# Who computes the remainders of the delta layer's weight tiles, and when: GpSimd at the end of a tile, or VectorE in the middle of the next

**Profile.** The page is one execution under the profiler, slowest core; times in us unless marked ns, Lnnn a source line. Parts: engine busy times, 40 slices in busy tenths (PEclk is TensorE's granted clock), DMA queues, the critical chain, the costliest instruction groups (busy, mean ns, idle before and its releaser), DMA issues.

```text
span 1448.5 us, 25678 instructions
## 1 busy us (share of the span) xinstructions
PE 1345.2 (93%) x9981; PEld 988.6 (68%) x9981; DVE 809.4 (56%) x2210; ACT 682.6 (47%) x1757; POOL 286.9 (20%) x206
## 2 busy tenths in 40 slices
PE   5999999999999997798989989989899899899998
PEld 4866666666544445687877878878688788785543
DVE  6245454454444326767587576675866666754243
ACT  6165454554545324255465463654554636544121
POOL 8211011110011133313132041221320412200000
PEclk9999999999999998899999999999999999999999
DMA  5100010010211211011020100110101111026121
GB/s 181 44 29 30 15 45 30 27 62 30 101 45 59 71 60 46 29 46 30 19 71 30 46 29 31 45 45 31 59 30 46 30 31 60 1 75 232 29 73 73
DMA packets 19416, 74.81 MB, mean 52 GB/s; under 512 B 3040, under 2 KB 3296, under 8 KB 17760
## 3 DMA queue, kind: packets, MB, share of 16 engines
q1 hardware_dynamic: 19296, 73.18, 15.0%
HBM read 61.04 MB, written 12.12 MB: 51 GB/s over the span
## 4 chain that ended last, share of the span: by engine, by line
PE 79%; DVE 14%; ACT 3%; DMA 2%; issue 2%; POOL 1%; SPq 0%; DVEq 0%
PE bank L1723 18%; PE bank L1619 16%; PE bank L1691 8%; PE bank L1763 4%; DVE arena L1351 4%; PE bank L1646 4%; PE bank L1738 3%; PE bank L1672 3%; PE bank L1657 3%; DVE arena L1391 2%; PE bank L1895 2%; PE bank L1909 2%; PE bank L1820 2%; PE bank L1912 2%; PE bank L1846 2%; PE bank L1794 2%
## 5 line engine op out<-in xcount | busy, mean ns | idle before, releaser
L1723 PE MATMUL bank<-hn_hi,w_hi 128*128 128x512 f32 x512 | 227.5, 444 | 0.0
L1723 PE MATMUL bank<-hn_hi,w_lo 128*128 128x512 f32 x512 | 206.0, 402 | 0.0
L1723 PE MATMUL bank<-hn_lo,w_hi 128*128 128x512 f32 x512 | 205.2, 401 | 0.0
L1619 PE MATMUL bank<-hn_hi,w_hi 128*128 128x512 f32 x320 | 139.7, 437 | 0.5 <-ACT arena L986 0.3
L1619 PE MATMUL bank<-hn_hi,w_lo 128*128 128x512 f32 x320 | 125.7, 393 | 0.0
L1619 PE MATMUL bank<-hn_lo,w_hi 128*128 128x512 f32 x320 | 125.6, 392 | 0.0
L916 POOL TENSOR_TENSOR w_lo<-arena,w_hi 128x1024 fp32r<-128x1024 f32 x30 | 74.9, 2497 | 243.0 <-ACT w_hi L1080 243.0
L1691 PE MATMUL bank<-arena 128*128 128x512 f32 x256 | 120.1, 600 | 0.0
L1723 PEld LDWEIGHTS bank<-hn_hi,w_lo 128*128 128x128 f32 x512 | 99.1, 194 | 22.9
L1723 PEld LDWEIGHTS bank<-hn_hi,w_hi 128*128 128x128 f32 x512 | 100.0, 195 | 16.8 <-ACT arena L1049 0.4
L1723 PEld LDWEIGHTS bank<-hn_lo,w_hi 128*128 128x128 f32 x512 | 100.1, 195 | 12.5
(11 more groups left out here) (231 smaller groups left out, 2683.4 us busy)
## 6 DMA issues: line engine op xcount, KB each, us to landing
arena<-in_w SPq DMA_DIRECT2D x52, 512.0 KB, 3.6
arena<-in_x SPq DMA_DIRECT2D x16, 512.0 KB, 4.7
arena<-gc_scratch SPq DMA_DIRECT2D x8, 1024.0 KB, 4.6
x_scratch<-arena SPq DMA_DIRECT2D x8, 512.0 KB, 2.6
arena<-x_scratch SPq DMA_DIRECT2D x8, 512.0 KB, 3.6
out<-arena SPq DMA_DIRECT2D x8, 512.0 KB, 2.6
oT_scratch<-arena SPq DMA_DIRECT2D x7, 512.0 KB, 5.3
arena<-oT_scratch SPq DMA_DIRECT2D x7, 512.0 KB, 8.0
```

What stands on the lines that cost most here:

```text
L1619: ins = te.matmul(bank[r % 2][:], wp[:, tile % 2, k], hp[:, k, hf * HALF:(hf + 1) * HALF], start=(k == 0 and m == 0), stop=(k == KT - 1 an ...
L1723: ins = te.matmul(b[:], wp[:, t % 2, k], hp[:, k, hf * HALF:(hf + 1) * HALF], start=(k == 0 and m == 0), stop=(k == KT - 1 and m == 2))
```

**Timings so far.**

| What | Before |
|---|---|
| Time, median of 3 runs | 1453.98 us (1452.45 to 1454.67) |
| Profiled execution, its own time | 1450.24 us |
| Its span | 1448.5 us |
| TensorE matmuls, busy | 1345.2 us (93%) |
| VectorE, busy | 809.4 us (56%) |
| ScalarE, busy | 682.6 us (47%) |
| GpSimd, busy | 286.9 us (20%) |
| Chain that ended last, by engine | PE 79%, DVE 14%, ACT 3%, DMA 2%, issue 2%, POOL 1% |
| Remainders on GpSimd (L916) | 30, mean 2497 ns, 74.9 us |

**Computes.**

```python
def deltanet_mixer(hn, w_in, conv_w, a_log, dt_bias, out_norm, w_out):
    proj = hn @ w_in                                   # q, k, v, gate, beta and decay inputs
    qkv = jax.nn.silu(short_conv_centred(proj[..., :n_qkv], conv_w))
    ...
    g = -jnp.exp(a_log) * jax.nn.softplus(a + dt_bias)
    o_fwd = gated_delta_chunked(q, k, v, g[:, :, 0], beta[:, :, 0])
    o_bwd = flip(gated_delta_chunked(flip(q), flip(k), flip(v), flip(g[:, :, 1]), flip(beta[:, :, 1])))
    o = o_fwd + o_bwd
    o = o * lax.rsqrt(jnp.mean(o * o, axis=-1, keepdims=True) + EPS) * out_norm
    return (o.reshape(b, s, B_VW) * jax.nn.silu(gate)) @ w_out
```

**Modification.** The event `ws` no longer has a part on GpSimd. A new event `wrest` of tile t+1 stands in the middle of tile t, after its first half of the tokens; there VectorE computes the remainder. ScalarE's part and the load queue's part of `ws` stay where they were, at the end of the tile. The remainders of tiles 0 and 1 stay with GpSimd.

```diff
                     ev.append(e)
                     if e[2:] == (1, KT - 1) and e[1] + 2 < NTILES:
                         ev.append(("ws", e[1] + 2))
+                    if e[2:] == (0, KT - 1) and 1 <= e[1] and e[1] + 1 < NTILES:
+                        ev.append(("wrest", e[1] + 1))
                 del stream[:n]
...
             for e in EV:
-                if e[0] == "ws":
-                    t = e[1]
-                    pool.wait_ge(w_rounded, t + 1)
-                    gp.tensor_tensor(w_lo[:, t % 2], ring1[:, t % 2], w_hi[:, t % 2].bitcast(F32), ALU.subtract).then_inc(w_split, 1)
-                elif e[0] == "etm":
+                if e[0] == "etm":
...
                         ve.scalar_tensor_tensor(dst, src, tap, dst, ALU.mult, ALU.add).then_inc(conv_done, 1)
+                elif e[0] == "wrest":
+                    t = e[1]
+                    dve.wait_ge(w_rounded, t + 1)
+                    ve.tensor_tensor(w_lo[:, t % 2], ring1[:, t % 2], w_hi[:, t % 2].bitcast(F32), ALU.subtract).then_inc(w_split, 1)
                 elif e[0] == "rec":
```

**Effect.** Run time went up by 1.7%.

The changed kernel took 1479.11 us (median of 4 runs, 1478.44 to 1479.95), the kernel before 1454.18 us (4 runs, 1452.45 to 1454.67). The ratio is 1.0173, with a 95% interval of 1.0158 to 1.0188: about 25 us slower.

The account below looks back on a forecast made before the run. The prediction took TensorE, busy 93% of the span, to set the time. It added 25 us for the late exponent load and subtracted 5 us for freed VectorE: 1454 + 25 - 5 = 1474 us, range 1456 to 1494.

Parts of the forecast that it names:

- The load lands late, and the tables with it: Load queue and VectorE: exponents land 4.3 to 7.8 us after leaving behind the remainder, tables 4.5 to 8 us late.
- The share that gets through: Per head, 3.5 us of the tables' lateness reaches the kernel's time: 7 x 3.5 = 25 us.
- The path to TensorE: Late tables delay GpSimd's masks, ScalarE's exponentials and recurrence steps, for which TensorE already waits 13.1 us in 7 heads.
- The 5 us given for a freed VectorE: VectorE: at most 54 us of GpSimd hold-ups removed against 38 us of added subtractions, mostly off the path; 5 us gain.
- The sum: Whole kernel: 1454 us plus 25 us for the late load minus 5 us for freed VectorE gives 1474 us.

Follow-up runs that it names:

- the tables 3.25 us after the taps: The kernel before, its load queue also waiting for TensorE's end of the next tile's first half before each weight load: 1456.48 us, ratio 1.0005.
- at 5.67 us: The changed kernel with the exponent load put ahead of the weight load in the 7 places behind the late wait: 1463.99 us, ratio 1.0065.

**Why the prediction was right, and where it was off.**

The prediction was 1474 us, range 1456 to 1494; 1479.11 us was measured. The main cause of the 25 us is the load queue. It waits in order; the wait for the remainder of a weight tile now ends half a tile later, and seven times the load of the next head's decay exponents stands behind that wait. In one head that load left 8.2 us before VectorE ended the convolution of K, and now leaves 1.6 us after it. VectorE then waits 35.5 us in all for those exponents, where it waited for none. With the queue's wait moved to where the remainder is computed, and VectorE still computing all 30, the kernel took 1455.59 us beside 1455.35 before. With the same delay put into the kernel in which GpSimd computes them, it took 1487.63 us beside 1456.68. So the delay is needed for the loss and suffices for it.

*The load lands late, and the tables with it.* The tables are what VectorE computes from the exponents, behind the last step (tap) of K's convolution. Foretold were 4.3 to 7.8 us from the remainder's end to the landing, and tables 4.5 to 8 us late. The load took 5.8 us and the tables came 6.3 us later (7.39 against 1.12 us after the taps). Right; the two loads leaving together lie between one alone and both in a row.

*The share that gets through.* Foretold were 3.5 us a head, 25 us in 7. Between the two kernels in which VectorE computes the remainders, one with the load in time (1455.59 us) and one with it late (1479.11 us), it was 23.5 us, 3.4 a head; between the two in which GpSimd computes them 31 us, 4.4 a head. The size was a judgement, and that it fits the first pair is luck; the runs show what it stands for. There is slack: with the tables 3.25 us after the taps the time did not move (1456.48 us beside 1455.35). Beyond it the loss grows fast: at 5.67 us it was 9 us (ratio 1.0065), at 7.39 us 25 us.

*The path to TensorE.* The prediction led it through GpSimd's masks, ScalarE's exponentials and ScalarE's recurrence steps. This holds in the first of the 7 heads, where TensorE stood 5.5 us for ScalarE. In the other six another wait comes first: VectorE, held in front of the tables, does not come to the gate product behind them, the bank that it empties stays full, and TensorE's next transpose waits, 14.6 us in 6 heads, where before it waited for that not at all. This step of the prediction failed, though not the sum: in an engine that works in order, what stands behind the waiting instruction is late too, whether it needs the data or not.

*The 5 us given for a freed VectorE.* The prediction set 38 us of subtractions against 54 us at most for which GpSimd had held VectorE up, and let 5 us of gain through. With the queue's wait moved, the ratio to the kernel before was 1.0006 (0.9995 to 1.0016), so there the term is 0 within about 2 us. The mechanism was right: 30 subtractions of 1.23 us, 37 us, were added to VectorE, and its busy time rose only 3.8 us in that kernel (813.2 against 809.4), so some 33 us, net, were given back. How GpSimd holds VectorE up shows in a tap of the kernel before, which was issued at 943.18 and ended at 946.27, 1.09 us after this remainder on GpSimd had ended at 945.18:

```profile
942.79 2.39 POOL L916 TENSOR_TENSOR w_lo<-arena,w_hi 128x1024 fp32r<-128x1024 f32 x1
```

So it did most of its work only when GpSimd was done. The Trainium skill says on the page "SBUF — State Buffer", section "Who interferes with whom", that a VectorE instruction with two inputs in SBUF contends with a GpSimd instruction that reads SBUF, for a port pair that is an exclusive lock. This trace agrees: that tap took 3.09 us, an undisturbed one 1.28.

The prediction held most of both to be off the path. In the chain that ended last one of each is on it, behind the Gram product of a head: the held tap in the kernel before, the remainder with the queue's wait moved:

```profile
943.26 3.02 DVE arena L1391
```

```profile
950.93 1.13 DVE w_lo L1395
```

There 1.7 us are given back and 1.1 us added, and the gain is small: from the Gram product to the inversion the 7 heads took 107.9 us before and 106.5 with the queue's wait moved.

*The sum.* The prediction added two effects that do not add. With the load late and GpSimd computing the remainders the kernel took 1487.63 us, with VectorE computing them 1479.11: a gain of 7 us by the ratios to the kernel before and 8.5 by the times, where it was 0 with the load in time. The traces give a reason of that size, though no run tried it: from the Gram product to the inversion the 7 heads took 122.0 us with GpSimd computing behind the late tables and 115.3 with VectorE. Counted in this order, the late load costs 31 us and the moved work gives back 7 to 9. The prediction's 25 and 5 were both too small, and the two errors nearly cancel: that the sum came within 5 us is in part luck.

**What to carry to other kernels.**

Before a producer is moved later, look at every queue that waits for it in order, and at what else stands behind that wait: the work moved here cost nothing, and a load that has nothing to do with it cost some 24 us (1479.11 us with it late, 1455.59 with it in time). When an event is moved, move the waits of all engines and queues for it too. A delay inside the slack costs nothing (1.7 us of waiting a head here), and beyond it may cost its whole length or more (tables 1.7 us later in each of 7 heads, at 7.39 in place of 5.67 us after the taps, cost 15 us), so a test must reproduce the whole delay before it may acquit it. And what freeing an engine is worth depends on what else the change delays: here 0 us with the load in time, 7 to 9 with it late.

**What the runs showed of the hardware that was not expected.**

TensorE's granted clock is lower in the changed kernel: a mean of 0.968 to 0.970 in its four executions, against 0.972 to 0.977 in 19 of the kernel before. It looks like a cause of its own. In the first of the 7 heads, after TensorE had stood 5.5 us, the clock was 0.50 (1.2 GHz) from 664 to 672 us, and the projection's matmuls took 0.63 us in place of 0.39. After the stop of 1.9 us at 953 us it was 0.85 and then 0.72 in the 4 us pieces from 953 to 961 us, a mean of its two levels, and the 18 matmuls and transposes up to the Gram product took 4.72 us, where the same 18 had taken 2.70 us before at 1.00. But where the load came 5.67 us after the taps, five of the six heads took 98.3 us at any mean clock from 0.95 to 1.00 (the first took 101.87 us at 0.93). That kernel's windows from one Gram product to the next (columns: length, then busy us and count of PE, PEld, DVE, ACT and POOL, granted clock, DMA share, GB/s):

```profile
949.63:1047.94 98.31, 89.02 (x918) 76.12 (x917) 67.53 (x164) 51.11 (x147) 14.68 (x13) 0.98 0.12 39
1047.94:1146.23 98.29, 87.83 (x919) 74.89 (x917) 67.61 (x164) 51.11 (x147) 14.68 (x13) 1.00 0.11 39
1146.23:1244.58 98.35, 91.63 (x919) 78.58 (x918) 67.59 (x164) 51.21 (x147) 14.68 (x13) 0.95 0.13 44
```

At a lower clock TensorE is busy for longer (91.63 against 87.83 us) in the same 98.3 us, so the clock used up idle time. That the waits for VectorE and the load set the length of a head there is argued, not shown. Where the load is not late it is otherwise: with the queue's wait moved to where VectorE computes the remainder, heads of mean clock 0.98 took 95.6 us and heads of 0.95 took 97.2 to 99.0 us. How much of the changed kernel's 25 us is the clock's was not tried apart: the clock and the time came back together when the load did (0.972 or 0.973), and fell together when the load alone was delayed (0.969 to 0.971).
